# Hybrid attention and RWKV-7 block on eight cores: odd value copies on another engine, a reordered front with idle products, and three products in other forms

**Profiler page.** One profiled execution on the slowest core, in us unless ns is written; L12 is line 12 of the kernel. 1 busy time (PEld: TensorE's weight loads), 2 busy tenths in 40 slices (PEclk: granted clock), 3 DMA queues, 4 the chain that ended last, 5 costly groups with the idle time before them and its releaser, 6 DMA issues.

```text
span 455.6 us, 9569 instructions; the slowest of 8 cores (439.2 to 455.6 us)
## 1 busy us (share of the span) xinstructions
PE 389.1 (85%) x4126; PEld 245.0 (54%) x4126; DVE 240.5 (53%) x415; ACT 168.2 (37%) x332; POOL 48.7 (11%) x93
## 2 busy tenths in 40 slices
PE   0289899979999997997888979898878894999994
PEld 0067677657767584353556746586756352333331
DVE  2695777854787489998862662135642216010003
ACT  3645444482345123015554453147770011011101
POOL 8210011110011002024000000002120000000000
PEclk9999999997999999899969897659995697899998
DMA  7854718313200704888535333499971898799900
GB/s 191 208 94 91 188 47 282 87 46 94 75 17 2 234 2 128 263 254 290 142 97 170 125 101 129 141 331 341 327 282 23 245 386 292 229 322 339 388 17 23
DMA packets 53051, 80.19 MB, mean 176 GB/s; under 512 B 7632, under 2 KB 29552, under 8 KB 53008
## 3 DMA queue, kind: packets, MB, share of 16 engines
q1 hardware_dynamic: 50080, 77.31, 53.9%
q10 hardware_dynamic: 2928, 2.26, 2.7%
HBM read 78.22 MB, written 1.05 MB: 174 GB/s over the span
## 4 chain that ended last, share of the span: by engine, by line
PE 64%; DVE 20%; ACT 7%; issue 6%; DMA 2%; SPq 0%; DVEq 0%; ACTq 0%
PE PS L506 18%; PE PS L542 12%; PE PS L553 10%; PE PS L719 4%; DVE Tt L1353 3%; ACT UV L1181 2%; PE PS L809 2%; DMA xs<-xT 2%; ACT SV L1170 2%; DVE PS L1381 2%; DVE stmp L1378 2%; DVE XX L1471 1%; PE PS L844 1%; PE PS L682 1%; PE PS L574 1%
## 5 line engine op out<-in xcount | busy, mean ns | idle before, releaser
L506 PE MATMUL PS<-r1h,whi 128*128 128x512 f32 x136 | 57.1, 420 | 10.0 <-DVE r1l L1248 5.5
L506 PE MATMUL PS<-r1l,whi 128*128 128x512 f32 x136 | 55.5, 408 | 0.0
L506 PE MATMUL PS<-r1h,wlo 128*128 128x512 f32 x136 | 55.4, 408 | 0.0
L939 ACT ACTIVATE ytmp<-PS 128x512 f32<-128x512 f32 (+2 forms) x17 | 9.8, 579 | 92.4 <-PE PS L553 62.1
L506 PEld LDWEIGHTS PS<-r1h,whi 128*128 128x128 f32 x136 | 27.1, 199 | 24.7 <-issue 18.3
L542 PE MATMUL PS<-panel,hf 128*64 128x512 f32 x128 | 31.3, 646 | 1.7 <-issue 1.7
L506 PEld LDWEIGHTS PS<-r1h,wlo 128*128 128x128 f32 x136 | 27.1, 199 | 6.1
L542 PE MATMUL PS<-ring,hown 128*64 128x256 f32 (+1 forms) x128 | 28.5, 552 | 2.1 <-DMA ring<-w_in 2.0
L506 PEld LDWEIGHTS PS<-r1l,whi 128*128 128x128 f32 x136 | 27.3, 200 | 5.4
L553 PE MATMUL PS<-panel,f 128*64 128x512 f32 x128 | 28.1, 594 | 0.0
L1587 DVE TENSOR_TENSOR f<-rl 128x512 f32<-128x512 f32 x4 | 2.8, 693 | 35.2 <-ACT rl L1215 35.2
(11 more groups left out here) (240 smaller groups left out, 723.0 us busy)
## 6 DMA issues: line engine op xcount, KB each, us to landing
ring<-w_in SPq DMA_DIRECT2D x32, 512.0 KB, 5.0
panel<-w_up SPq DMA_DIRECT2D x16, 1024.0 KB, 8.6
panel<-w_down SPq DMA_DIRECT2D x16, 1024.0 KB, 13.1
raw<-w_in SPq DMA_DIRECT2D x17, 512.0 KB, 4.2
ring<-w_br SPq DMA_DIRECT2D x8, 512.0 KB, 3.9
panel<-w_br SPq DMA_DIRECT2D x4, 1024.0 KB, 8.4
panel<-w_out SPq DMA_DIRECT2D x4, 1024.0 KB, 15.8
xs<-xT SPq DMA_DIRECT2D x4, 512.0 KB, 8.2
```

The source lines that it names most:

```text
L506: r = mm(bank(bank_), w[:, n % 2, kc, :], x[:, kc, :], start=(kc == 0 and k == 0), stop=(kc == KC - 1 and k == 2))
L939: A(ytmp[j % 2][0:k, 0:ncol], bank(6 + j % 2)[0:k, 0:ncol], ACT.Copy).then_inc(S("job_ev"), 1)
```

**Timings so far.**

- median of 3 runs: 456.81 us (449.84 to 460.25)
- profiled execution: 457.31 us
- its slowest core (core 0), span: 455.6 us
- spans of the eight cores: 439.2 to 455.6 us
- TensorE busy: 389.1 us, 85% of the span
- TensorE weight loads: 245.0 us
- VectorE busy: 240.5 us, 53%
- ScalarE busy: 168.2 us, 37%
- GpSimd busy: 48.7 us, 11%
- chain that ended last: TensorE 64%, VectorE 20%, ScalarE 7%, issue 6%, DMA 2%
- HBM read: 78.22 MB, 174 GB/s over the span

**Task.**

```
h    = rmsnorm(x) ; proj = h @ w_in          # q | k | v | r,k,v | w,a,g low rank | gates
A    = attention over the own and the previous chunk of 64 frames,
       16 query heads, 2 key heads, learned sinks, relative bias
z    = z + (z_prev - z) * shift              # token shift ahead of the RWKV branch
S_t  = S * w + s_kk * (kk*a) + v * k         # delta rule state, one 64x64 matrix per head
y    = S_t r ; groupnorm ; + bonus ; * (sigmoid(gd) @ w_gate_up)
m    = sigmoid(gA) * (A @ Wb0) + sigmoid(gB) * (B @ Wb1)
x    = x + rmsnorm(m @ w_out)
out  = x + rmsnorm(relu(rmsnorm(x) @ w_up)^2 @ w_down)
```

**Modification.**

- The odd heads' value copies of every chunk go from ScalarE's `tokens_out` to VectorE (`odd_values`). `v_ev` now counts the even copies, a new semaphore `v_ev_odd` the odd ones; TensorE and GpSimd wait for both.
- Front: `w_low(3 + 2m)` comes earlier in VectorE's order; after m = 3 and m = 7 the maximum on VectorE comes ahead of the shifted values, and logarithm and exponential on ScalarE come ahead of `k_scaled(m + 1)`.
- Idle products (`keep_busy`): full f32 products of `ones` with itself into a bank that nobody reads then. Nine ahead of the sum of squares, five ahead of the first slab, five after the output product, three and one after the first two square sums.
- The output product goes head by head in pairs: the two halves of `RB`, then the two halves of `rT`.
- The gate product takes `sg` as the stationary operand: four products of 512 columns, a copy on ScalarE into `ytmp[1]`, four transposes on TensorE between `to_tokens(0)` and `to_tokens(1)`, and then the copy to `gS`.
- Own keys: one load of 256 columns in place of five, one group of 8 products in place of two, and four narrow copies into `kd`.

```diff
@@ -122,7 +122,7 @@
     relb = at_kib("relb", [16], 154)
 
     ring = [at_kib(f"ring{i}", [PK, T], 160 + 4 * i) for i in range(RING)]
-    kvw = at_kib("kvw", [KC, 3 * P], 176)
+    kvw = at_kib("kvw", [KC, 2 * P], 176)
     bias = at_kib("bias", [KC, P], 176)
     lg = at_kib("lg", [KC, P], 180)
     pT = at_kib("pT", [KC, P], 184)
@@ -234,6 +234,11 @@
 
         return bank(2 + 3 * (c % 2))
 
+    def values(c, odd):
+
+        return (SV[c % 2][64:128].rearrange("p (n two) j -> p n two j", two=2)[:, :, odd, :],
+                v_bank(c)[64 * odd:64 * odd + 64].rearrange("p (n j) -> p n j", j=HD))
+
     def group(g, hh):
 
         return bank(3 + g)[64 * hh:64 * hh + 64, 0:4 * HD].rearrange("p (h i) -> p h i", h=4)
@@ -352,11 +357,7 @@
             slab(2 + 2 * m, RV0 + P * m)
             if m == 1:
 
-                for g in range(2):
-                    for p in range(2):
-                        sp.dma_start(kvw[:, :, P * g + 64 * p:P * g + 64 * p + 64],
-                                     win_s[:, :, K0 + 64 * g:K0 + 64 * g + 64]).then_inc(S("kvw_in"), 16)
-                sp.dma_start(kvw[:, :, 2 * P:], win_s[:, :, V0:V0 + P]).then_inc(S("kvw_in"), 16)
+                sp.dma_start(kvw[:], win_s[:, :, K0:K0 + 2 * P]).then_inc(S("kvw_in"), 16)
             if m == 3:
                 for n in range(RING):
                     panel(n)
@@ -490,7 +491,8 @@
         pool.wait_ge(S("s_zero"), 1)
         for c in range(1, NCH):
 
-            pool.wait_ge(S("v_ev"), 2 * c + 2)
+            pool.wait_ge(S("v_ev"), c + 1)
+            pool.wait_ge(S("v_ev_odd"), c + 1)
             pool.wait_ge(S("uvv"), c)
             after(pool, "ds_mm", 2 * (c - 1))
             if c < 2:
@@ -586,11 +588,19 @@
                 combine(behind)
 
 
+        def keep_busy(n, spare=5):
+
+            for _ in range(n):
+                mm(bank(spare).rearrange("p (a b) -> p a b", b=P), ones[:], ones[:].unsqueeze(1).to_broadcast([P, 4, P]),
+                   start=True, stop=True)
+
         pe.wait_ge(S("set"), 7)
+        keep_busy(9)
         pe.wait_ge(S("sqs"), KC - 1)
         mm(bank(7), ones[:], sqs[:], start=True, stop=True).then_inc(S("rms0_mm"), 1)
         pe.wait_ge(S("tab_in"), 48)
         mm(bank(6)[0:16, 0:BETA], relb[0:32, :], oneh[0:32, :], start=True, stop=True).then_inc(S("rms0_mm"), 1)
+        keep_busy(5)
         pe.wait_ge(S("w_lo"), 1)
         for kc in range(KC + 2):
             if kc < KC:
@@ -643,15 +653,13 @@
         head_squares(1)
 
 
-        pe.wait_ge(S("kvw_in"), 16 * 5)
+        pe.wait_ge(S("kvw_in"), 16)
         pe.wait_ge(S("hown"), 1)
         pe.wait_ge(S("k_sh"), KC)
-        for g in range(2):
-            for kc in range(KC):
-                r = mm(bank(0)[:, P * g:P * g + P], kvw[:, kc, P * g:P * g + P], hown[:, kc, :], start=(kc == 0),
-                       stop=(kc == KC - 1))
         for kc in range(KC):
-            r = mm(bank(0)[:, 2 * P:3 * P], hown[:, kc, :], kvw[:, kc, 2 * P:], start=(kc == 0), stop=(kc == KC - 1))
+            mm(bank(0)[:, 0:P], kvw[:, kc, 0:P], hown[:, kc, :], start=(kc == 0), stop=(kc == KC - 1))
+        for kc in range(KC):
+            r = mm(bank(0)[:, P:2 * P], hown[:, kc, :], kvw[:, kc, P:], start=(kc == 0), stop=(kc == KC - 1))
         r.then_inc(S("kv_mm"), 1)
 
         for n in range(KC // 2):
@@ -664,7 +672,7 @@
                 pe.wait_ge(S("sc_ev"), 2 * (i - 1))
             elif i == 0:
                 pe.wait_ge(S("bt"), 4)
-                pe.wait_ge(S("kv_ev"), 2)
+                pe.wait_ge(S("kv_ev"), 1)
                 pe.wait_ge(S("tw"), KC)
             else:
                 pe.wait_ge(S("ta"), KC)
@@ -821,10 +829,10 @@
         pe.wait_ge(S("wg_in"), 32)
         pe.wait_ge(S("sg"), 4)
         pe.wait_ge(S("job_ev"), GB_J + 1)
-        for m in range(KC):
-            ms_ = slice(P * m, P * m + P)
-            mm(bank(7)[:, CH * m:CH * m + CH], wg[:, 0, ms_], sg[:, 0, :], start=True, stop=False)
-            r = mm(bank(7)[:, CH * m:CH * m + CH], wg[0:GDN - P, 1, ms_], sg[0:GDN - P, 1, :], start=False, stop=True)
+        for k, rows in ((0, P), (1, GDN - P)):
+            for half in range(2):
+                r = mm(bank(7)[64 * half:64 * half + 64, :], sg[0:rows, k, :], wg[0:rows, k, T * half:T * half + T],
+                       start=(k == 0), stop=(k == 1))
         r.then_inc(S("g_mm"), 1)
         combine(BA_J)
 
@@ -843,7 +851,8 @@
                     for mm_ in range(4):
                         r = tr(bank(hh)[:, P * mm_:P * mm_ + P], bk[:, 4 * hh + mm_, c, :], ident[:])
                     r.then_inc(S("bk_mm"), 1)
-                after(pe, "v_ev", 2 * (c - 1))
+                after(pe, "v_ev", c - 1)
+                after(pe, "v_ev_odd", c - 1)
                 for b in range(2):
                     m = 4 * hh + 2 * b
                     r = tr(v_bank(c).rearrange("p (hh e b j) -> p hh e b j", hh=2, e=2, b=2)[:, hh, :, b, :],
@@ -851,13 +860,18 @@
                 r.then_inc(S("v_mm"), 1)
 
         to_tokens(0)
+        pe.wait_ge(S("g_ev"), 1)
+        for i in range(4):
+            r = tr(bank(7).rearrange("p (two i t) -> p two i t", two=2, i=4)[:, :, i, :], ytmp[1][:, P * i:P * i + P], ident[:])
+        r.then_inc(S("g_mm"), 1)
         to_tokens(1)
         pe.wait_ge(S("s_zero"), 1)
         for c in range(NCH):
             for g in range(2):
 
                 after(pe, "st", 4 * (c - 1) + 2 * g + 2)
-                pe.wait_ge(S("v_ev"), 2 * c + 2)
+                pe.wait_ge(S("v_ev"), c + 1)
+                pe.wait_ge(S("v_ev_odd"), c + 1)
                 for x in range(8):
                     i, hh = x // 2, x % 2
                     h = 8 * hh + 4 * g + i
@@ -887,15 +901,16 @@
         pe.wait_ge(S("rT_in"), 64)
         pe.wait_ge(S("bk_ev"), 2 * (NCH - 1))
         last = (NCH - 1) % 2
-        for m in range(KC):
-            for e in range(2):
-                h = hcol(m // 4, e, m % 4)
-                o_ = bank(m // 4)[64 * e:64 * e + 64, HD * m:HD * m + HD]
-                mm(o_, RB[:, h, :], UV[last][:, h, :], start=True, stop=False)
-                r = mm(o_, rT[0:64, h, :], SV[last][0:64, h, :], start=False, stop=True)
-            if m % 4 == 3:
-                r.then_inc(S("y_mm"), 1)
-
+        for i in range(2):
+            for m in range(4 * i, 4 * i + 4):
+                heads = [(hcol(i, e, m % 4), bank(i)[64 * e:64 * e + 64, HD * m:HD * m + HD]) for e in range(2)]
+                for h, o_ in heads:
+                    mm(o_, RB[:, h, :], UV[last][:, h, :], start=True, stop=False)
+                for h, o_ in heads:
+                    r = mm(o_, rT[0:64, h, :], SV[last][0:64, h, :], start=False, stop=True)
+            r.then_inc(S("y_mm"), 1)
+
+        keep_busy(5)
         for m in range(KC):
             if m % 4 == 0:
                 pe.wait_ge(S("yn"), m // 4 + 1)
@@ -914,7 +929,9 @@
             r.then_inc(S("ss_own"), 1)
 
         square_sum(0)
+        keep_busy(3, 6)
         square_sum(1)
+        keep_busy(1, 6)
         run(*range(UP_J, DOWN_J + 2))
         square_sum(2)
 
@@ -1013,17 +1030,20 @@
             w_hi(4 + 2 * m)
             if m + 1 < KC:
                 low_rank(m + 1)
-                k_scaled(m + 1)
             if m % 4 == 3:
 
                 act.wait_ge(S("ss"), m // 4 + 1)
                 A(inv8[:], inv8[:], ACT.Ln).then_inc(S("inv"), 1)
                 act.wait_ge(S("inv"), 2 * (m // 4) + 1)
                 A(inv8[:], inv8[:], ACT.Exp, scale=-0.5).then_inc(S("inv"), 1)
+            if m + 1 < KC:
+                k_scaled(m + 1)
 
         act.wait_ge(S("kv_mm"), 1)
-        A(flat(kd), bank(0)[:, 0:2 * P], ACT.Copy).then_inc(S("kv_ev"), 1)
-        A(vtok[:], bank(0)[:, 2 * P:3 * P], ACT.Copy).then_inc(S("kv_ev"), 1)
+        for g in range(2):
+            for e in range(2):
+                A(kd[64 * e:64 * e + 64, g, :], bank(0)[64 * g:64 * g + 64, 0:P], ACT.Copy)
+        A(vtok[:], bank(0)[:, P:2 * P], ACT.Copy).then_inc(S("kv_ev"), 1)
 
         for e in range(2):
             src = bass.AP(tensor=beta_t, offset=e * CH * BETA + CH - 1, ap=[[BETA - 1, CH], [2 * CH * BETA, KC], [1, P]])
@@ -1143,8 +1163,7 @@
             jobs_done(unit_slot[u + 1] - 1, unit_slot[u + 1])
             attention(u)
         act.wait_ge(S("g_mm"), 1)
-        act.wait_ge(S("bonus_p"), 1)
-        A(gS[:], v8(bank(7)), ACT.Copy).then_inc(S("g_ev"), 1)
+        A(ytmp[1][:], bank(7), ACT.Copy).then_inc(S("g_ev"), 1)
 
         act.wait_ge(S("rt"), 1)
         dst = rT[0:64].rearrange("p (hh e mm) t -> p e hh mm t", hh=2, e=2)
@@ -1166,12 +1185,13 @@
                     A(by_half(BK[c % 2], hh), heads(bank(hh)), ACT.Copy).then_inc(S("bk_ev"), 1)
             act.wait_ge(S("v_mm"), 2 * c + 2)
             after(act, "uvv", c - 1)
-            for odd in range(2):
-                A(SV[c % 2][64:128].rearrange("p (n two) j -> p n two j", two=2)[:, :, odd, :],
```

(33 more changed lines are left out.)

**Predicted.** TensorE's own queue was taken as the bound, through waits, lower clock and non-overlapping products. Terms summed to 29.4 us for core 0, less 3 for the other cores, giving 430.9 and, against the median, 430.5 us; range 420 to 442.

**Outcome.** Faster: a run takes 4.4% less time than it did.

The changed kernel took 432.78 us, median of four runs (429.12 to 434.37), beside 455.07 us for the kernel before; the ratio is 0.956, 95% interval 0.950 to 0.961. Run again later, beside the kernel before, the ratio was 0.950 (0.943 to 0.957). The forecast of 430.5 us is 2.3 us under the first median and the range holds it. Executions in which the cores of one die ran at a lower clock are left out of every ratio, which leaves some experiments one time or none.

What follows compares the result with a forecast made beforehand.

Steps and rivals of the forecast that it cites:

- Front, idle products: Ahead of the sum of squares and first slab: warm products gain 0.5 us there and 2.8 us at the first slabs.
- Front, order: Slab steps: earlier `w_low` removes a 1.4 us wait; norms ahead of scaled keys remove the m = 3 stall, 5.8 us.
- Own keys: Own keys' product: 16 products of 128 columns become 8, halving 3.84 us, 1.9 us gained.
- Gate: Gate product: 10.0 us falls to 3.5 cold, less a longer path to the first state product; net 6.1 us.
- State: State recurrence: one value copy leaves ScalarE, the bound, saving 0.6 us in each of five full chunks, 3.0 us.
- Output product and idle products: Output product: new order takes 5.6 us, gaining 5.7; with idle products' lateness and warmer work after, 5.0 us taken.
- Square sums: Idle products at the square sums: the next 48 panel records take 10.53 us instead of 13.48, 2.9 us gained.
- The idle products run cold: Rival: gaps already lowered the clock, so idle products end late at output, front and square sums; about 439 us, chance 0.2.
- Weights that do not keep up: Rival: from 289 to 352 us loads come later, and 14 us return as waits for panels; 444.5 us, chance 0.06.
- The front that does not do what it says: Rival: ScalarE, waiting for norms, holds the k copy and TensorE still stalls; 5.8 back, 436 us, chance 0.06.
- Density that lowers the clock: Rival: denser products on eight cores lower the mean clock; at 0.85 the time is 469 us, chance 0.02.
- 9.8 us of cold pieces: Slab and panel products at the lower clock: 2.6 + 2.8 + 1.5 + 2.9 us, kept against the skill's under 1%.

Runs made afterwards that it cites:

- the mended kernel: Changed kernel with gate's VectorE operations behind the first chunk's state, rT loads on the weights' queue, three idle products after output, not five: 426.98 us, one run.

**Why the prediction came out, point by point.**

- **Front, idle products** (0.5 + 2.8): 2.1 us. The 2.8 were core 0's own: its first stage was the longest of the kernel before (24.4 us, median 23.6), and even there the stage gained 2.5 of the 3.3.
- **Front, order** (1.4 + 5.8): 1.4 and 4.7. The mechanism is as put. The stall is 3.06 us on every core, and the cold products behind it cost 1.6 in the median (7.3 for 24), not the 2.8 of core 0; on cores 1, 3 and 4 of the kernel before they were not cold at all (5.7).
- **Own keys** (1.9): 1.8.
- **Gate** (6.1, ends 3.5 and 8): this term failed. The forecast counts to the first state product; there the median core gained 4.2 us (15.9 to 11.7). To the first u product the stage gained 3.5, and undone it is 2.6. Three figures were off. The old product was priced at core 0's cold 10.0 us; it took 7.3 to 9.9 on the eight cores, 7.6 in the median. The new one was to take 3.5, cold; it took 2.0. And the first state product was to come 8.2 us after the copy "by these widths"; it came 9.1 to 11.1 after it, 9.6 in the median (on core 4 at 291.69, 11.1 after). The prediction named both queues, the odd values behind the gate and the loads behind the copy, but added up durations and did not ask what VectorE would wait for at their head. Together they cost 4.0 us, as the mended kernel's 5.6 shows: 2.7 for the order on VectorE, the rest mostly for the issue, which is not new. On core 0 the whole term came to 7.2 (18.4 to 11.2), more than forecast: there the faster new product outweighs the wait, which is luck.
- **State** (3.0): 3.4 in its stage, 4.1 undone, by the 0.6 us per chunk that was forecast.
- **Output product and idle products** (5.0): 4.7, made up much as forecast. The new order takes 5.7 us in the median, where 5.6 was forecast, and gains 5.5 on the kernel before (11.2) and 6.8 on the old order put back. The idle products lost 0.5; 5.0 - 5.7 had them lose 0.7. The Trainium skill, "TensorEngine Tiling (Array Packing)", Key Properties, says that changing the tiling mode drains TensorE. The trace agrees: a pair in one mode takes the 0.26 us that a single product takes where every product changes the mode.
- **Square sums** (2.9): 1.9 undone. The stage gained 4.2; the other 2.3 us stay open. They are no waits, as TensorE's idle time is the same in the kernel before and without these products. On the cores of the kernel before that stage ranged from 75.2 to 78.7 us, 77.0 and more on the four whose mean granted clock in it was 0.89 (0.91 to 0.93 on the other four; 0.92 on the six cores without these products); on those of the changed one from 72.5 to 74.1.
- **Not foreseen**: 1.7 us lost ahead of the inverse. None of the experiments that undid a part removed it (59.3 to 61.3 in all of them). Most of it comes as waits for the weights' loads: TensorE waits 5.1 to 7.6 us for them in that stage, 6.6 in the median, and 4.1 to 5.8, 5.4 in the median, in the kernel before. Why the loads are later is not shown; the last section has what the pairs of cores say of it.
- **Rivals.** The idle products run cold: true at the output, where their lateness costs 2.8 us and they still leave the clock up. In the front three cores ran them cold at no cost, and at the square sums three cores are half a us late. Weights that do not keep up: no wait for a panel stands in the tail; the loss is in one stage in the middle, which the rival did not name. The front that does not do what it says: no wait of TensorE over 0.9 us is left between 40 and 140 us on any core. Density that lowers the clock: no, the mean granted clock rose on every core.

The prediction weighed the Trainium skill, "TensorE: Matmul & The Clock Gate", Part 1, which puts the ramp penalty under 1% of a typical span, against 9.8 us of cold pieces. All idle products together are worth 2.1 - 0.5 + 1.9 = 3.5 us, 0.8%. The page was nearer. The cold pieces were real, but part went with the stall and part was paid for with late idle products.

**What to carry to other kernels.**

When an operation moves onto another engine, write down what stands ahead of it in that engine's order and which wait is at the head: the copy cost 0.7 us, the wait in front of it 2.7. An idle product that keeps the clock up has a budget, the wait that it fills, and one too many costs as much as the clock gives back; count them at the lower clock, because they may start there: five took 4.6 us in one place and 7.2 in another. Price a step on the median core, not on the slowest: the slowest is where the accidents are, as core 0's 10.0 us for the gate product was.

**What the runs showed of the hardware.**

From the first score product to the inverse a core takes 57.7 us at best, in the kernel before as in nine of the kernels run here. Who gets that time goes with the order in which two neighbours (0 and 1, 2 and 3, and so on) reach the stage. In 56 pairs from 14 profiled executions, the core that came first to the stage was shorter by over 0.5 us in 42 and longer in 10; for pairs taken otherwise (0 with 2, 0 with 4) it was 27 to 20 and 30 to 19. In the old order of the front core 4 came 0.4 us ahead of core 5 and took 57.7 us, core 5 61.7. Their waits in that stage (us in total, times, longest), first core 4, then core 5:

```profile
PE PS L555 <- DMA ring<-w_in: 2.5, 3, 1.4
PE PS L544 <- DMA ring<-w_in: 2.2, 2, 2.1
```

```profile
PE PS L555 <- DMA ring<-w_in: 3.7, 2, 2.9
PE PS L544 <- DMA ring<-w_in: 3.0, 2, 2.6
```

Windows of 10 us from 176, again core 4, then core 5 (clock, DMA share and GB/s at the end):

```profile
176.00:186.00 10.00, 9.08 (x27) 3.28 (x28) 9.44 (x17) 1.02 (x3) 0.31 (x2) 1.00 0.98 296
```

```profile
176.00:186.00 10.00, 7.57 (x14) 2.35 (x15) 9.43 (x18) 0.00 (x0) 0.00 (x0) 0.83 0.86 235
```

The later core gets 235 GB/s where the earlier gets 296, waits 2 us more, and then works for a time at the lower clock. It is not this pair alone: from 27 to 37 us after the start of the stage the earlier core got the higher rate in 43 of the 56 pairs, 268 GB/s against 249 in the median.

Cores 0 and 1 of the kernel before were 5.6 us apart and both took 57.7. The changed kernel's cores arrive within 0.9 us of each other (before: 5.6), which may be why the stage is 1.7 us longer. That is not shown: the other three pairs of the kernel before, 1.5 to 3.8 us apart, have a slowed core each as well (60.4 to 61.3). The Trainium skill, "HBM Reference", Specifications (TRN2), says that the two cores of a domain share its bandwidth; the trace fits it, since the order shows far more in neighbours than in other pairs, though the loss shows here at rates under the 358 GB/s that the page gives as a core's share. No run shifted one core on purpose, so this rests on the pairs alone.
